# Convolution taps of a state space layer kept as 32x32 diagonal blocks and multiplied in row and column tiles

## The chip, the cores and the metric

The kernel runs on the 8 cores of one Trainium2 chip, as one launch. Every core works through the same program on its own share of the tokens and exchanges little with the others. The metric is the device time in microseconds (us) until the slowest core is done; the lower the better. A core has five engines with an instruction stream each: TensorE (matmuls; the profile writes PE, and PEld for its weight loads), VectorE (DVE), ScalarE (ACT), GpSimd (POOL) and SyncE (SP), which here issues DMAs. They work on SBUF (128 partitions); TensorE writes its results to PSUM (8 banks of 2 KB in each of 128 partitions).

## What is computed

One layer of a decoder step: a mixer (an S5 state space model beside differential attention), attention to a memory of 256 tokens, and a gated feed-forward network, over 512 prompt tokens and 8 sequences of 4 new tokens, with a model width of 1024. The change touches the output of the state space model alone:

```
def s5_mix(u, h0_re, h0_im, lam_re, lam_im, log_dt, b_re, b_im, c_re, c_im, d_skip):
    ...
    uf = u.astype(f32).reshape(b, t, N_SSM_GROUPS, SSM_GROUP)      # 32 groups of 16 channels
    lam_bar = jnp.exp(lam * dt)
    b_bar = ((lam_bar - 1.0) / lam)[..., None] * lax.complex(...b_re, ...b_im)
    bu = jnp.einsum("btgh,gph->btgp", uf.astype(jnp.complex64), b_bar)
    bu = bu.at[:, 0].add(lam_bar * h0)
    ...
    _, h = lax.associative_scan(combine, (a, bu), axis=1)          # h[t] = lam_bar * h[t-1] + bu[t]
    y = jnp.real(jnp.einsum("btgp,ghp->btgh", h, c)) + d_skip * uf
```

The channels of a group mix with each other only, so a matrix over 512 channels consists of 16x16 blocks on its diagonal.

## The kernel before

Each core has 68 tokens of its own: 64 of the prompt and one sequence of 4 new ones. Nearly all its time goes into products with weights. A weight unit of 1 MB (128 partitions x 2048 floats) is loaded by SP into a slot of a ring (L368), ScalarE rounds it to a high half `w_hi` (L437, `high_until`), VectorE computes the rest as a low half `ring_lo` (L340, `low`), and TensorE multiplies three times: high by high, low by high, high by low (L1317, L1318 and L1319 in `tokens_in`, L1332 in another helper). The order on each engine is the order in which the program is written; there is no scheduler. Engines wait for each other on named semaphores.

The S5 output is computed in blocks of CH = 4 steps. With NB = 17 blocks of 4 tokens (OB = 17 columns), the 68 tokens of a core are laid out as 4 steps x 17 blocks. A token's output has three parts: its own skip D u, the *taps* (what the inputs of the same block, d = 0 to 3 steps earlier, contribute through the state), and the state at the start of the block. The 512 channels are SF = 4 feature tiles f of 128 channels; each tile has 8 groups, and in blocks of 32 channels q = 0 to 3 there are two groups each.

- TensorE (L1545) multiplies `b0` with the powers in `c_pad` and `c_out` and leaves the taps in PSUM bank 4 as [128 rows, f, d, 32 columns]: for row block q only the 32 columns of that block. It signals `fir_full`.
- ScalarE had zeroed `fir` (L625, helper at L533), an SBUF array [128, 4 tiles, 4 steps, 128 columns], and copies the four row blocks of bank 4 to the 32x32 blocks on its diagonal (L638); each copy raises `fir_out`.
- VectorE waits for `fir_out` and adds D times the identity to the taps of step 0, once for each f (L1153), raising `fir_ready`.
- TensorE, after the attention outputs (L1559 to L1563), waits for `fir_ready` and goes through f = 0 to 3. For each f it makes a burst: four matmuls of the taps, 128 x 128 channels by 68, 51, 34 and 17 columns (L1573), then 32 matmuls of the state, 128 x 32 by 17 columns in four column tiles (L1579). All are float32, and each of them is two weight loads and two matmuls in the trace. A burst is accumulated in one of the banks 5, 4, 6 and 5. Between f = 1 and 2, and between f = 2 and 3, stands a weight unit of the memory values (`mv`, 24 matmuls and 24 loads with L1317 to L1319). f = 3 waits until ScalarE has read the first result out of bank 5 (`yT`).
- ScalarE reads the attention output (L643, `o_n`), then the four S5 results. VectorE scales the attention output (L1159), TensorE transposes it (L1586).

Of the kernel before, what the change touches and what calls it, by code (L numbers as in the profile page):

```python
# [14 lines left out]
F32 = mybir.dt.float32  # L15
# [6 lines left out]
P = 128  # L22
# [81 lines left out]
def build(nc, A, O):  # L104
# [56 lines left out]
    sp = at("sp", [P, 28, CT_N], F32, SPT)  # L161
    pw = at("pw", [P, 2, 5, CT_N], F32, take(640))
# [44 lines left out]
    fir = at("fir", [P, SF, CH, P], F32, ROT)  # L207
# [49 lines left out]
    def bank(i):  # L257
        return pall[:, i, :]
# [158 lines left out]
    def _(e):  # L417
# [207 lines left out]
        zero(fir[:].rearrange("p f d c -> p (f d) c"), SF * CH).then_inc(S("zeroed"), 1)  # L625
# [7 lines left out]

        e.wait_ge(S("zeroed"), 6)
        e.wait_ge(S("fir_full"), 1)
        for q in range(4):
            rows = slice(32 * q, 32 * q + 32)
            e.activation(fir[rows, :, :, rows], bank(4)[rows, :].rearrange("p (f d c) -> p f d c", f=SF, d=CH), ACT.Copy).then_inc(S("fir_out"), 1)  # L638
# [169 lines left out]
    def _(e):  # L808
# [342 lines left out]
        e.wait_ge(S("fir_out"), 4)  # L1151
        for f in range(SF):
            e.scalar_tensor_tensor(out=fir[:, f, 0, :], in0=ident[:], scalar=par[:, SSM_D + f:SSM_D + f + 1], in1=fir[:, f, 0, :],  # L1153
                                   op0=ALU.mult, op1=ALU.add).then_inc(S("fir_ready"), 1)
# [150 lines left out]
    def _(pe):  # L1305
# [260 lines left out]
        e.wait_ge(S("fir_ready"), SF)  # L1566
        e.wait_ge(S("scans"), 1)
        e.wait_ge(S("u_own"), 1)
        for f in range(SF):
            if f == 3:  # L1570
                e.wait_ge(S("yT"), 1)
            for d in range(CH):
                mm(bank(S5_BANK[f])[:, f * T + d * OB:(f + 1) * T], fir[:, f, d, :], u_own[:, f, 0:CH - d, :].rearrange("p j b -> p (j b)"), start=d == 0, stop=False,  # L1573
                   skip_group_check=True)
            for j in range(CH):
                for r in range(2):
                    for q in range(4):
                        ct = 4 * f + q
                        ins = mm(bank(S5_BANK[f])[32 * q:32 * q + 32, f * T + j * OB:f * T + (j + 1) * OB], c_out[:, j, r, ct, :], hs[:, r, ct, :], start=False,  # L1579
                                 stop=j == CH - 1 and r == 1, skip_group_check=True)  # L1580
            ins.then_inc(S("s5_y"), 1)
            if f in (1, 2):
                memory_values(1, (f - 1,))
# [28 lines left out]
        for i in range(4):  # L1612
# [3 lines left out]
            if i == 0:  # L1616
                e.wait_ge(S("y2_sq"), 1)
                e.wait_ge(S("fir_out"), 4)
# [202 lines left out]
```

## Time and profile before

| | us |
| --- | --- |
| median of 3 runs (lowest to highest) | 353.21 (352.77 to 354.02) |
| profiled execution | 353.77 |
| its span on the slowest core (core 6) | 351.9 |
| spans of the 8 cores | 347.2 to 351.9 |
| TensorE busy | 326.5 (93% of the span) |
| VectorE busy | 261.7 (74%) |
| ScalarE busy | 209.7 (60%) |
| GpSimd busy | 9.2 (3%) |

The span runs from the first to the last instruction of core 6; the profiled execution adds 1.9 us around it. The granted clock of TensorE is between 0.990 and 0.996 of full speed on all cores. A row of the trace in time order gives the start of a group of like instructions in us from the start of the span, the time it covers, the engine, the line, the operation with what it writes and reads, the shapes and the count, and, in square brackets, the idle time of the engine just ahead with what ended it. "issue" there means that the engine waited for nothing that the profile shows. The end of a matmul is modelled, so the next group can start a little ahead of it.

### The profile page before, as it was taken

To read this page: it belongs to the slowest core of one execution; us is meant where nothing else is said; L and a number is where in the kernel's file an instruction comes from. 1 tells how busy PE (TensorE), PEld (TensorE's weight loads), DVE (VectorE), ACT (ScalarE), POOL (GpSimd) and SP (SyncE) were. 2 spreads that over 40 slices of the span, in tenths; PEclk is the share of its full clock that TensorE was granted. 3 is DMA by queue.
4 is the path that set the end of the run, shared out by engine and by line. 5 is a ranking of instruction groups with operands and counts; after the bars stand their busy time and mean duration, and the time that the engine had idled before them with its cause. 6 is when DMAs were issued, how large, how long until landed. Compare 5 with 4: busy or idle time off the path is not lost.

```text
span 351.9 us, 7347 instructions; the slowest of 8 cores (347.2 to 351.9 us)
## 1 busy us (share of the span) xinstructions
PE 326.5 (93%) x3137; PEld 299.6 (85%) x3137; DVE 261.7 (74%) x441; ACT 209.7 (60%) x292; POOL 9.2 (3%) x11
## 2 busy tenths in 40 slices
PE   1999999989999999999999988989999999999991
PEld 1999999968999889978999977989978888888860
DVE  0759999968697679971579784665998888888733
ACT  1789250747643855365677835774976666666451
POOL 4000000050000000000000000000000000000000
PEclk9999999999999999999999999999999999999997
DMA  6999302372030943889287997399999999997001
GB/s 171 307 256 370 122 13 109 129 251 103 2 121 0 215 176 115 259 258 302 86 251 289 316 326 228 106 311 331 328 333 348 339 354 324 346 345 259 0 0 32
DMA packets 14152, 75.05 MB, mean 213 GB/s; under 512 B 3500, under 2 KB 3884, under 8 KB 5928
## 3 DMA queue, kind: packets, MB, share of 16 engines
q1 hardware_dynamic: 11232, 71.38, 61.4%
q10 hardware_dynamic: 2568, 2.16, 2.2%
q0 software_dynamic: 320, 1.05, 0.9%
q8 instruction: 24, 0.39, 0.5%
q14 instruction: 8, 0.07, 0.1%
HBM read 73.73 MB, written 0.85 MB: 212 GB/s over the span
## 4 chain that ended last, share of the span: by engine, by line
PE 76%; DVE 11%; ACT 6%; issue 2%; DMA 2%; another core or an unknown queue 2%; DVEq 0%; ACTq 0%
PE pall L1317 15%; PE pall L1319 14%; PE pall L1318 14%; PE pall L1332 13%; DVE ring_lo L340 5%; PE pall L1347 3%; DMA first<-in_first 2%; PE pall L1386 2%; ACT w_hi L437 2%; PE pall L1364 1%; PE pall L1559 1%; PE pall L1594 1%; DVE y_tok L1212 1%; PE pall L1681 1%
## 5 line engine op out<-in xcount | busy, mean ns | idle before, releaser
L340 DVE TENSOR_TENSOR ring_lo<-ring,w_hi 128x2048 fp32r<-128x2048 f32 x59 | 134.0, 2285 | 25.6 <-ACT w_hi L437 25.2
L437 ACT ACTIVATE w_hi<-ring 128x2048 fp32r<-128x2048 f32 x59 | 110.7, 1908 | 6.3 <-PE pall L1332 3.3
L1317 PE MATMUL pall<-w_hi,x_hi 128*68 128x256 f32 (+2 forms) x304 | 85.9, 283 | 1.6 <-DVE ring_lo L340 1.6
L1319 PE MATMUL pall<-w_hi,x_lo 128*68 128x256 f32 (+2 forms) x304 | 85.3, 281 | 0.0
L1318 PE MATMUL pall<-ring_lo,x_hi 128*68 128x256 f32 (+2 forms) x304 | 85.1, 280 | 0.0
L1317 PEld LDWEIGHTS pall<-w_hi,x_hi 128*68 128x68 f32 (+2 forms) x304 | 44.5, 146 | 4.3 <-DVE ring_lo L340 2.1
L1318 PEld LDWEIGHTS pall<-ring_lo,x_hi 128*68 128x68 f32 (+2 forms) x304 | 44.3, 146 | 1.5
L1319 PEld LDWEIGHTS pall<-w_hi,x_lo 128*68 128x68 f32 (+2 forms) x304 | 44.3, 146 | 0.8 <-issue 0.2
L770 ACT ACTIVATE sil<-pall,small 68x256 f32<-68x256 f32 x11 | 5.2, 470 | 26.2 <-PE pall L1319 26.2
L1332 PE MATMUL pall<-x_hi,w_hi 128*128 128x256 f32 x96 | 19.4, 284 | 0.0
L1332 PE MATMUL pall<-x_hi,ring_lo 128*128 128x256 f32 x96 | 19.2, 282 | 0.0
L1332 PE MATMUL pall<-x_lo,w_hi 128*128 128x256 f32 x96 | 19.2, 281 | 0.0
L1317 PE MATMUL pall<-w_hi,mn_hi 128*128 128x256 f32 x64 | 18.6, 290 | 0.6 <-DVE ring_lo L340 0.6
L1317 PE MATMUL pall<-w_hi,hT_hi 128*68 128x512 f32 x44 | 17.4, 396 | 1.6 <-DVE hT_lo L823 1.6
L1332 PE MATMUL pall<-mn_hi,w_hi 128*128 128x256 f32 x64 | 18.3, 286 | 0.1
L1319 PE MATMUL pall<-w_hi,mn_lo 128*128 128x256 f32 x64 | 18.0, 282 | 0.0
L1318 PE MATMUL pall<-ring_lo,mn_hi 128*128 128x256 f32 x64 | 18.0, 281 | 0.0
L1332 PE MATMUL pall<-mn_lo,w_hi 128*128 128x256 f32 x64 | 18.0, 281 | 0.0
L1332 PE MATMUL pall<-mn_hi,ring_lo 128*128 128x256 f32 x64 | 17.9, 280 | 0.0
L1319 PE MATMUL pall<-w_hi,hT_lo 128*68 128x512 f32 x44 | 17.3, 394 | 0.0
L1318 PE MATMUL pall<-ring_lo,hT_hi 128*68 128x512 f32 x44 | 17.3, 392 | 0.0
L1386 PE MATMUL pall<-first 128*128 128x128 f32 x50 | 8.4, 337 | 7.5 <-DMA first<-in_first 7.5
(323 smaller groups left out, 646.8 us busy)
## 6 DMA issues: line engine op xcount, KB each, us to landing
ring<-in_w_units SPq DMA_DIRECT2D x61, 1024.0 KB, 10.1
xn<-in_x_win ACTq DMA_DIRECT2D x2, 516.0 KB, 9.5
xn<-in_x_win SPq DMA_DIRECT2D x2, 516.0 KB, 12.2
m_raw<-in_mem_win SPq DMA_DIRECT2D x1, 1024.0 KB, 24.9
mkT_s<-in_mem_k_cache SPq DMA_DIRECT2D x1, 1024.0 KB, 7.2
mv_s<-in_mem_v_cache SPq DMA_DIRECT2D x1, 1024.0 KB, 10.5
consts<-in_consts SPq DMA_DIRECT2D x1, 640.0 KB, 17.1
ring<-in_w_first ACTq DMA_DIRECT2D x2, 256.0 KB, 10.7
```

What stands on the lines that cost most here:

```text
L340: e.tensor_tensor(ring_lo[r][:], ring[r][:], high(n)[:].bitcast(F32), ALU.subtract).then_inc(S("w_lo"), 1)
L437: e.activation(high(u)[:], ring[place[u]][:], ACT.Copy).then_inc(S("w_hi_ready"), 1)
L770: e.activation(sil[:, p % 2, :], bank(2 + 2 * (p % 2))[0:T, 0:256], ACT.Silu, scale=col(C_RS + 3, rows=T)).then_inc(S("sil"), 1)
L1212: e.scalar_tensor_tensor(out=y_tok[:, half], in0=zg[:, half], scalar=col(C_RS + 2 * i, rows=T), in1=y_tok[:, half], op0=ALU.mult, op1=ALU. ...
L1317: mm(out, x_h, wh[:, cols], start=first, stop=False)
L1318: mm(out, x_h, wl[:, cols], start=False, stop=False)
L1319: return mm(out, x_l, wh[:, cols], start=False, stop=last)
L1332: ins = mm(out, wt[:, cols], x[part][:, k, :], start=k == 0 and s_, stop=k == KT - 1 and t_)
L1347: ins = mm(out, wt[:, cols], x[part][:, k, :], start=k == 0 and s_, stop=k == KT - 1 and t_)
L1364: ins = mm(bank(4 + q)[:, r * NB:(r + 1) * NB], b4[rows, r, f, d, :], uT[rows, f, CH - 1 - d, :], start=d == 0, stop=d == CH - 1)
L1386: mm(bank(b)[:, 0:P], ones[:], ones[:], start=True, stop=True)
L1559: mm(bank(7)[0:OWN, cols], pT[:, h, k, :], v_tok[:, k, cols], start=k == 0, stop=k == 3)
```

## The change

The taps stay as small blocks. `fir` becomes [128 rows, f, d, 32 columns], as bank 4 has them, a quarter of its size. ScalarE no longer zeroes it and no longer copies the diagonal blocks; the semaphore `fir_out` goes, also at L1617. VectorE builds a 32-column identity for each row block by adding the two halves of a constant (`eye32`), multiplies it with D (`skip`), waits for `fir_full` itself, copies the taps of steps 1 to 3 from bank 4, adds `skip` to those of step 0 in the same pass that takes them from PSUM, and raises `fir_ready` once. TensorE multiplies every tap in four matmuls of 32 x 32, one for each row block q, into the 32 PSUM partitions of that block: 16 matmuls for each f in place of 4. The sums are the same but for the zeros that are no longer multiplied.

```diff
-    fir = at("fir", [P, SF, CH, P], F32, ROT)
+    fir = at("fir", [P, SF, CH, 32], F32, ROT)
...
+    eye32 = sp[:, 18:20].rearrange("p a b -> p (a b)")
+    skip = sp[:, 20:28].rearrange("p a b -> p (a b)").rearrange("p (f c) -> p f c", f=SF)
...
         e.wait_ge(S("scans"), 1)
-        zero(fir[:].rearrange("p f d c -> p (f d) c"), SF * CH).then_inc(S("zeroed"), 1)
...
-        e.wait_ge(S("zeroed"), 6)
-        e.wait_ge(S("fir_full"), 1)
-        for q in range(4):
-            rows = slice(32 * q, 32 * q + 32)
-            e.activation(fir[rows, :, :, rows], bank(4)[rows, :].rearrange("p (f d c) -> p f d c", f=SF, d=CH), ACT.Copy).then_inc(S("fir_out"), 1)
...
-        e.wait_ge(S("fir_out"), 4)
-        for f in range(SF):
-            e.scalar_tensor_tensor(out=fir[:, f, 0, :], in0=ident[:], scalar=par[:, SSM_D + f:SSM_D + f + 1], in1=fir[:, f, 0, :],
-                                   op0=ALU.mult, op1=ALU.add).then_inc(S("fir_ready"), 1)
+        done(add(eye32, stack[:, 0:32], stack[:, 32:64]))
+        done(mul(skip, eye32.unsqueeze(1).broadcast_to([P, SF, 32]), par[:, SSM_D:SSM_D + SF].unsqueeze(2).broadcast_to([P, SF, 32])))
+        e.wait_ge(S("fir_full"), 1)
+        taps = bank(4).rearrange("p (f d c) -> p f d c", f=SF, d=CH)
+        e.tensor_copy(fir[:, :, 1:CH], taps[:, :, 1:CH])
+        add(fir[:, :, 0], taps[:, :, 0], skip).then_inc(S("fir_ready"), 1)
...
-        e.wait_ge(S("fir_ready"), SF)
+        e.wait_ge(S("fir_ready"), 1)
...
             for d in range(CH):
-                mm(bank(S5_BANK[f])[:, f * T + d * OB:(f + 1) * T], fir[:, f, d, :], u_own[:, f, 0:CH - d, :].rearrange("p j b -> p (j b)"), start=d == 0, stop=False,
-                   skip_group_check=True)
+                for q in range(4):
+                    rows = slice(32 * q, 32 * q + 32)
+                    mm(bank(S5_BANK[f])[rows, f * T + d * OB:(f + 1) * T], fir[rows, f, d, :], u_own[rows, f, 0:CH - d, :].rearrange("p j b -> p (j b)"),
+                       start=d == 0, stop=False, skip_group_check=True)
...
-                e.wait_ge(S("fir_out"), 4)
```

The order of TensorE's instructions at the bursts, before: a row is one matmul of the program (two in the trace) with its line, what it writes and reads, and the rows and columns of its operand; here from the attention outputs of the last head to the burst of f = 1.

```order
L1562 MATMUL pall<-d_v,pT_s 4x128 x2
L1563 MATMUL pall<-v_new,pT_s 4x128
L1573 MATMUL pall<-u_own,fir 128x68 [waits u_own,scans,fir_ready]
L1573 MATMUL pall<-u_own,fir 128x51
L1573 MATMUL pall<-u_own,fir 128x34
L1573 MATMUL pall<-u_own,fir 128x17
L1579 MATMUL pall<-hs,c_out 32x17 x32
```

The same place on TensorE with the change, whose L1572 is the line of the taps and L1578 that of the state.

```order
L1559 MATMUL pall<-d_v,pT_s 4x128 x2
L1560 MATMUL pall<-v_new,pT_s 4x128
L1572 MATMUL pall<-u_own,fir 32x68 [waits u_own,scans,fir_ready]
L1572 MATMUL pall<-u_own,fir 32x68 x3
L1572 MATMUL pall<-u_own,fir 32x51 x4
L1572 MATMUL pall<-u_own,fir 32x34 x4
L1572 MATMUL pall<-u_own,fir 32x17 x4
L1578 MATMUL pall<-hs,c_out 32x17 x32
```

Each burst has 48 matmuls in place of 36, or 192 loads and matmuls in the trace in place of 144; nothing stands at another place in the order.

VectorE before, around the writes of `fir`, between the low halves of two weight units.

```order
L340 TENSOR_TENSOR ring_lo_64<-ring_50,w_hi_78 128x2048 [waits w_hi_ready]
L1132 MEMSET m_rstd 128x32 [waits mk_own]
L1153 SCALAR_TENSOR_TENSOR fir<-consts,first,fir 128x128 [waits fir_out]
L1153 SCALAR_TENSOR_TENSOR fir<-consts,first,fir 128x128 x3
L340 TENSOR_TENSOR ring_lo_65<-ring_51,w_hi_80 128x2048 [waits w_hi_ready]
L1137 TENSOR_SCALAR small<-small 68x4 [waits o_ss]
```

VectorE at the same place with the change; `sp` holds `eye32` and `skip`, and `pall` is PSUM.

```order
L342 TENSOR_TENSOR ring_lo_64<-ring_50,w_hi_78 128x2048 [waits w_hi_ready]
L1127 MEMSET m_rstd 128x32 [waits mk_own]
L815 TENSOR_TENSOR sp<-consts 128x32
L812 TENSOR_TENSOR sp<-sp,first 128x128 [waits dve_own]
L1150 COPY fir<-pall 128x4x96 [waits fir_full,dve_own]
L815 TENSOR_TENSOR fir<-pall,sp 128x4x32
L342 TENSOR_TENSOR ring_lo_65<-ring_51,w_hi_80 128x2048 [waits w_hi_ready]
L1132 TENSOR_SCALAR small<-small 68x4 [waits o_ss]
```

Four additions behind a wait for ScalarE have become two small preparations, which wait for nobody, and two reads of PSUM behind a wait for TensorE.

## Rows read from the trace of the kernel before

**Rows 1.** The page: busy us (part 1), a queue (3), the chain (4).

```profile
PE 326.5 (93%) x3137; PEld 299.6 (85%) x3137; DVE 261.7 (74%) x441; ACT 209.7 (60%) x292; POOL 9.2 (3%) x11
...
q8 instruction: 24, 0.39, 0.5%
...
PE 76%; DVE 11%; ACT 6%; issue 2%; DMA 2%; another core or an unknown queue 2%; DVEq 0%; ACTq 0%
```

**Rows 2.** Time order, TensorE, core 6: start, us, line, tiles, count, idle.

```profile
162.15 1.07 PE L1573 MATMUL pall<-u_own,fir 128*128 128x68 f32 x8
163.15 0.74 PE L1579 MATMUL pall<-hs,c_out 128*32 128x17 f32 x64
...
164.81 0.74 PE L1579 MATMUL pall<-hs,c_out 128*32 128x17 f32 x64
165.48 0.38 PE L1317 MATMUL pall<-w_hi,mn_hi 128*128 128x256 f32 x1
...
168.42 0.96 PE L1573 MATMUL pall<-u_own,fir 128*128 128x68 f32 x8
169.31 0.50 PE L1579 MATMUL pall<-hs,c_out 128*32 128x17 f32 x36
170.12 0.43 PE L1579 MATMUL pall<-hs,c_out 128*32 128x17 f32 x28 [0.31 <-issue]
170.48 0.39 PE L1317 MATMUL pall<-w_hi,mn_hi 128*128 128x256 f32 x1
...
174.99 0.47 PE L1586 MATMUL pall<-consts,o_n 68*128 68x68 f32 x4
```

**Rows 3.** Time order, ScalarE and VectorE of core 6.

```profile
154.57 2.41 ACT L638 ACTIVATE fir<-pall 32x512 f32<-32x512 f32 x4
...
157.01 1.14 DVE L1153 SCALAR_TENSOR_TENSOR fir<-consts,first,fir 128x128 f32<-128x128 f32 x4 [2.19 <-ACT fir L638]
...
162.32 0.27 ACT L643 ACTIVATE o_n<-pall 68x128 f32<-68x128 f32 x1 [5.33 <-PE pall L1563]
...
165.47 2.29 DVE L340 TENSOR_TENSOR ring_lo<-ring,w_hi 128x2048 fp32r<-128x2048 f32 x1 [7.31 <-ACT w_hi L437]
...
169.81 0.69 DVE L1159 TENSOR_TENSOR o_n<-pall,small 68x512 f32<-68x512 f32 x1
...
173.63 0.47 ACT L583 ACTIVATE mv_tok<-pall,small 128x256 f32<-128x256 f32 x1 [2.39 <-PE pall L1319]
```

**Rows 4.** Time order, TensorE of core 7, burst of f = 2.

```profile
168.75 0.43 PE L1579 MATMUL pall<-hs,c_out 128*32 128x17 f32 x28 [0.60 <-issue]
```

**Rows 5.** DMA view, queue 8: 161.0-161.1, 167.7-167.8, 171.3-171.4, 179.6-179.8 (packets, MB, share).

```profile
q8 instruction: 1, 0.02, 54.9%
...
q8 instruction: 1, 0.02, 55.5%
...
q8 instruction: 1, 0.02, 75.4%
...
q8 instruction: 1, 0.02, 34.4%
```

**Rows 6.** Time order, TensorE of core 6, attention scores (L1499).

```profile
118.08 0.28 PE L1332 MATMUL pall<-mn_hi,ring_lo 128*128 128x256 f32 x1
118.29 1.93 PE L1499 MATMUL pall<-kT,qT 64*64 64x512 f32 x8
```

**Rows 7.** Line view, L1499 and L1579: shortest/median/longest ns, first to last start.

```profile
L1499 PE MATMUL pall<-kT,qT x16: 589/589/640, 118.3 to 127.4; 64*64 64x512 f32 x16
...
L1579 PE MATMUL pall<-hs,c_out x256: 183/183/204, 163.1 to 174.9; 128*32 128x17 f32 x128
```

**Rows 8.** Windows: us, PE, PEld, DVE, ACT, POOL (count), clock, DMA share, GB/s.

```profile
162.00:167.70 5.70, 5.70 (x164) 5.44 (x163) 2.23 (x2) 5.36 (x13) 0.00 (x0) 1.00 0.98 328
167.70:172.00 4.30, 3.99 (x92) 3.84 (x91) 3.92 (x14) 3.54 (x5) 0.00 (x0) 1.00 0.34 123
```

**Rows 9.** SP's waits: line <- releaser: total us, count, longest.

```profile
SPq L368 <- PE pall L1319: 175.4, 38, 23.1
```

## The prediction

> **What bounds the kernel now.** I read the page's busy shares and chain first, then the stretch around the convolution taps in time order, engine by engine. TensorE is busy 93% of the span and has 76% of the chain [rows 1]. None of its idle time lies ahead of the taps: the row at 162.15 names no wait [rows 2]. So the taps cost what TensorE spends on them, and not what ScalarE and VectorE spend on making them: TensorE reaches L1573 at 162.15, while VectorE's last four writes of `fir` began at 157.01 and took 1.14 us [rows 3], some 4 us earlier.
>
> On TensorE the four feature tiles f = 0 to 3 are bursts of L1573 (the taps) and L1579 (the carried state): f = 0 and 1 follow each other from 162.15, then 48 loads and matmuls of a `mv` unit, then f = 2 at 168.42, another such unit from 170.48, and f = 3; the bursts end at 174.99 with the transposes of L1586 [rows 2]. That end, 12.84 us after 162.15, is what I move; what follows starts from TensorE's results (below).
>
> Inside f = 2 there is a hole: 36 matmuls of L1579, 0.31 us "issue", then 28 more [rows 2]. On core 7 the same hole stands ahead of the same 28, with 0.60 us [rows 4]. It is tied to a place in the program, not to data. The page has a queue "instruction" with 24 packets of together 0.39 MB, 16 KB each; 3137 loads and 3137 matmuls over 24 packets are 261 each, and at 62 bytes (0.39 MB over 6274) a packet holds about 256 [rows 1]. On core 6 one such packet starts between 167.7 and 167.8 and takes 0.89 us (55.5% of 16 engines' 0.1 us), and the next between 171.3 and 171.4 [rows 5]. The first ends near 168.66 and TensorE goes on at 170.12, 1.46 us later. I read the hole as TensorE having run out of instructions.
>
> **The change part by part.** ScalarE loses the zeroing of `fir` and four copies (2.41 us from 154.57), all of it ahead of a 5.33 us wait for TensorE that ends at 162.32 [rows 3]. Worth nothing. VectorE loses the 1.14 us of L1153 and gets a 32-column addition, a 128-element product, a copy of 384 elements from PSUM and a 128-element addition. By L1159, 0.69 us for 512 elements from PSUM, the copy is about 0.55, the others 0.2 to 0.35 each by L1153's 0.29 (1.14 / 4) [rows 3]: 1.4 us. VectorE is idle from 154.82 (157.01 less its wait of 2.19), so they end near 156.3, 5.8 us before 162.15. If that cover were gone each 0.1 us would count, but nothing here takes it away. The wait for `fir_full` moves from ScalarE to VectorE; it was met by 154.57, when ScalarE's copies began behind it, and the work behind it, the low half at 165.47, waits 7.31 us for ScalarE anyway [rows 3]. Taking away the fourth wait for `fir_out` at the `y_ss` matmuls is worth nothing, it was long met.
>
> TensorE: each feature tile had 4 taps in 8 loads and 8 matmuls; now 16 in 32 and 32. Before, a block takes 1.00 us for f = 0 and 1 (162.15 to 163.15) and 0.89 for f = 2 and 3 (168.42 to 169.31) [rows 2]. After, four tiles, one per 32 rows and columns, may run side by side. Price per column: 8 records of 512 columns on two 64-row tiles take 1.93 us, 0.589 to 0.640 each [rows 6, 7], so they run two at a time, in steps of 0.43 us ((1.93 - 0.64) / 3), 0.84 ns a column. So 68 columns take 57 ns, 51 take 43; the 34 and 17 I put at 35, as in L1579, where 64 records, four column tiles side by side, start within 0.56 us (0.74 less the last one's 0.18) [rows 2, 7]. Two passes: 2 x (57 + 43) + 4 x 35 = 0.34 us, and 0.11 until L1579 can start (a record of 0.18 less the 0.07 by which L1579 now starts ahead of a block's end, 1.07 against 1.00): **0.45 us**. Entering a small tile mode from a full one costs 0.09: L1332 starts at 118.08 and L1499 0.21 later [rows 6], against 0.12 between full matmuls (24 from 165.48 to 168.42); f = 2 and 3 pay it. Gross gain 2 x 0.55 + 2 x 0.35 = 1.8 us, and 2.1 with the 0.31 us hole.
>
> These tiles write one PSUM bank at the same time. So do the two row tiles of L1499, in different partitions, and they overlap [rows 6]. The Trainium skill (TensorEngine Tiling (Array Packing), Restrictions and Gotchas) says that different row tiles cannot access the same PSUM bank simultaneously; the trace does not bear that out for different partitions, and what it would give is a rival below.
>
> **Instructions.** Now the hole. A tile's burst grows from 144 to 192 instructions and runs faster. Counting back 256 from the hole: 72 of L1579, 16 of L1573, 48 and a wait in the `mv` unit, so 119 in L1579 of f = 1: that block begins 144 + 16 + 9 = 169 instructions after 162.15. Nothing ahead of 162.15 changes on TensorE, so in the new program the same boundary stands 169 - 64 = 105 into L1579 of f = 0, and the next one 23 + 192 + 41 later: after 40 of the 48 in the first `mv` unit.
>
> First boundary: reached at 162.15 + 0.45 + 105/128 x 0.66 = 163.14. Its packet starts between 161.0 and 161.1 and takes 0.88 us [rows 5]; with the same 1.46 it is usable near 163.4. TensorE waits 0.26 us. Then 0.12 for the rest of f = 0, 1.11 for f = 1 and 40/48 of 2.94 us (165.48 to 168.42): second boundary at 167.1.
>
> Second packet: in the trace its block was entered at 164.86 (9 of 128 into L1579 of f = 1) and the packet came 2.9 us later. When is it there now, with entry at 163.4? Early end: like the packet after the hole, 1.2 us after 170.12: usable at 163.4 + 1.2 + 0.9 + 1.46 = 167.0, no wait. Late end: at the same time as before, 170.12, because the DMA queues are 98% busy from 162 to 167.7 and 34% after [rows 8], the packet came just as they emptied, and the weight loads in them are the same. The same lag of 2.9 us gives 168.65. I take **169.8**, nearest to the late end, since only the quick packet found idle queues.
>
> From there: 8/48 of the unit 0.49, f = 2 with 0.09 + 0.45 + 0.66 = 1.20, the second unit 2.94, f = 3 1.20: 5.83 us. The bursts end at 175.63 instead of 174.99: **0.65 us later** (0.64, to the nearest 0.05); 0.96 at the late end, 0.51 earlier at the same lag, 2.06 earlier at the early end (167.1 + 5.83).
>
> Does it pass through? ScalarE's `mv_tok` at 173.63 had waited 2.39 us for TensorE [rows 3], so ScalarE stops no shift of up to 2 us either way; the weight loads are issued as TensorE frees slots (38 of SP's waits, 175.4 us, end with L1319 [rows 9]) and move along. I pass it one to one. The profiled execution took 353.77 us with a span of 351.9 on core 6; 353.77 + 0.65 = 354.4. That execution lies 0.56 above the median of the runs, so the forecast is 353.21 + 0.65 = **353.9**.
>
> **The rivals.** *Instructions in time*: the second packet is early and only the 0.26 us remain. For it: on 171.3 a packet needed only 1.2 us. Against: the queues are full in this stretch. 353.2 - 2.06 = 351.2. The Trainium skill (Runtime: NRT & Kernel Launch, Instruction fetch mechanics) says that crossing a 16 KiB block boundary is mostly hidden; the holes of 0.31 to 0.60 us do not agree, and by it the time would be 350.9. *In between*: the lag of 2.9 us holds, 352.7. *A second late packet*: the boundaries after that lie at f = 3's first taps and, 256 later, near the end of L1594's 64. The last one's packet came in the trace between 179.6 and 179.8 [rows 5], usable near 182.2; L1594 would now need it near 179.6. If it stays there TensorE loses 2.6 us; if it follows its block, which is entered once the queues are no longer full (34% after 167.7 [rows 8]), nothing. Midway 1.3: 355.2. *Row tiles one after another* (slower; the change does not do what it says): a block takes 4 x 0.34 + 0.11 = 1.47 us; in f = 0 and 1 that hides in the wait for the second packet, in f = 2 and 3 it adds 2.0 to the forecast: 355.9. Rows 6 speak against it. It decides from 0.65 us a block, where f = 2 and 3 bring the loss over 1.06.
>
> **How the numbers follow.** A measurement of this kernel can tell about 0.3%, 1.06 us, from no change. Chances: forecast with the packet between 169.2 and 170.2: 0.47, of it 0.40 within 0.3% and 0.07 slower. In between: 0.14 (0.05 faster, 0.09 same). In time: 0.15, faster. Second late packet: 0.16 (0.02 same, 0.14 slower). Row tiles in series: 0.08, slower. Together faster 0.20, same 0.51, slower 0.29. The range leaves out half of "in time" below, the series and the worst of the second late packet above, some 0.2 in all: 351.2 to 355.4.
>
> **What would show it.** Right: a block of taps of about 0.45 us; "issue" idle time of 0.2 to 0.7 us inside the state matmuls of f = 0, and of some 2.7 us in the first `mv` unit after about 20 of its 24 matmuls; none in f = 2; L1586's transposes near 13.5 us after the first taps. Wrong: no idle time there and a faster kernel; taps in steps of one tile; or the hole at another place, which would mean that it is not the count of instructions.

## The result and the profile after

| | before | after |
| --- | --- | --- |
| median, us (15 runs each, on the same chips) | 354.13 | 356.53 |
| ratio with 95% interval | | 1.0085 [1.0067, 1.0104] |
| profiled execution, us | 353.77 | 358.06 |
| spans of the 8 cores, us | 347.2 to 351.9 | 349.5 to 356.3 |
| from the first taps to the first transpose, 8 cores, us | 12.57 to 13.12 | 15.27 to 17.76 |

The kernel is about 3.0 us slower by the ratio (0.85% of 354.13), where 0.65 was predicted; 356.53 lies outside the range of 351.2 to 355.4. Ratios, here and below, are taken from the fast executions alone and against the kernel before on the same chip, because in some executions and on some chips one die or all cores are granted a lower clock (there the kernel before takes 361 to 363 us), and a comparison that was mostly of that kind has medians only.

The page of the kernel after, from core 4: busy us, the queue of the instructions, the shares of the chain. They answer to [rows 1].

```profile
PE 329.2 (92%) x3233; PEld 301.7 (85%) x3233; DVE 261.8 (73%) x441; ACT 205.7 (58%) x287; POOL 9.1 (3%) x11
...
q8 instruction: 25, 0.41, 0.5%
...
PE 74%; DVE 11%; ACT 6%; issue 3%; DMA 3%; another core or an unknown queue 2%; SPq 0%; DVEq 0%; ACTq 0%
```

TensorE has 96 more matmuls, as the change says, yet it is busy 2.7 us longer (core 4 after, core 6 before) although the taps became cheaper. Where that comes from is seen in time order, TensorE of core 6 after (L1572 the taps, L1578 the state, L1314 to L1316 the memory values, L1585 the transposes); it answers to [rows 2].

```profile
161.89 0.31 PE L1572 MATMUL pall<-u_own,fir 32*32 32x68 f32 x7
...
162.00 0.49 PE L1572 MATMUL pall<-u_own,fir 32*32 32x68 f32 x25
162.42 0.64 PE L1578 MATMUL pall<-hs,c_out 128*32 128x17 f32 x52
163.87 0.31 PE L1578 MATMUL pall<-hs,c_out 128*32 128x17 f32 x12 [0.81 <-issue]
164.11 0.52 PE L1572 MATMUL pall<-u_own,fir 32*32 32x68 f32 x32
164.56 0.74 PE L1578 MATMUL pall<-hs,c_out 128*32 128x17 f32 x64
165.23 0.38 PE L1314 MATMUL pall<-w_hi,mn_hi 128*128 128x256 f32 x1
...
170.99 0.58 PE L1316 MATMUL pall<-w_hi,mn_lo 128*128 128x256 f32 x1 [3.13 <-issue]
...
172.14 0.82 PE L1572 MATMUL pall<-u_own,fir 32*32 32x68 f32 x32
172.88 1.06 PE L1578 MATMUL pall<-hs,c_out 128*32 128x17 f32 x64
173.87 0.58 PE L1314 MATMUL pall<-w_hi,mn_hi 128*128 128x256 f32 x1
...
178.53 0.52 PE L1572 MATMUL pall<-u_own,fir 32*32 32x68 f32 x32
178.99 0.74 PE L1578 MATMUL pall<-hs,c_out 128*32 128x17 f32 x64
179.65 0.47 PE L1585 MATMUL pall<-consts,o_n 68*128 68x68 f32 x4
```

A block of taps lasts 0.45 us (164.11 to 164.56), against 1.00 and 0.89 before. The hole in f = 2 is gone. Two others have come: 0.81 us after 52 of the 64 matmuls of f = 0, and 3.13 us in the first `mv` unit after 20 of its 24. And behind the long hole everything is slower: the taps of f = 2 take 0.74 us (172.14 to 172.88), and the second `mv` unit 4.66 us (173.87 to 178.53), where before both units took 2.94. The windows of core 6 after say why (us, busy of PE, PEld, DVE, ACT, POOL with counts, granted clock, DMA share, GB/s).

```profile
164.00:168.50 4.50, 3.85 (x128) 3.56 (x123) 2.86 (x6) 4.47 (x4) 0.00 (x0) 1.00 0.92 341
168.50:171.00 2.50, 0.01 (x1) 0.01 (x1) 2.26 (x9) 0.49 (x2) 0.00 (x0) 0.94 0.28 105
171.00:177.00 6.00, 6.00 (x114) 5.70 (x115) 1.74 (x1) 2.46 (x3) 0.00 (x0) 0.50 0.03 8
178.60:180.00 1.40, 1.40 (x101) 1.32 (x100) 0.00 (x0) 0.70 (x2) 0.00 (x0) 1.00 0.36 35
```

From 171 to 177 the granted clock is 0.50, the lower level of 1.2 GHz; by 178.6 it is back at 2.4. The packet of instructions that TensorE had waited for starts between 168.5 and 168.6 (DMA view of core 6, queue 8, that tenth of a microsecond; it answers to [rows 5]):

```profile
q8 instruction: 1, 0.02, 54.9%
```

It takes 0.88 us (54.9% of 16 engines' 0.1), and TensorE resumes 1.6 us after its end. Its block had been entered at 163.87, 4.6 us ahead, and it came as the weight transfers ran out (the DMA engines are 0.92 busy until 168.5 and 0.28 after).

Two kernels without holes, found below, give the bursts alone: 12.32 us with the large taps, 10.62 with the small ones. With them core 6 goes from 12.84 to 17.76 us so: -1.70 (the tiles), -0.52 (the old hole, 0.31, and 0.21 lost around it), +3.94 (the new holes), +3.20 (the lower clock and the restarts): +4.92. From the first transpose to the end it is 176.9 us before and 176.4 after, so the shift goes through. Over the eight cores the second hole is 2.03 to 3.13 us, the granted clock goes to 0.50 at its end or soon behind it on each, and what comes on top of the holes is 1.64 to 3.31 us. The way from the first taps to the first transpose grows by 2.3 to 4.9 us; core 6, on which the prediction was worked out, has the most.

### The profile page after: what moved, and what is told of

It is laid out like the page before. It is cut to its first block, busy times and chain, and to the rows that moved or that the text cites. A ratio compares the mean times of both kernels' runs of the same rounds, so it can differ in the third digit from the quotient of the medians.

```text
span 356.3 us, 7533 instructions; the slowest of 8 cores (349.5 to 356.3 us)
## 1 busy us (share of the span) xinstructions
PE 329.2 (92%) x3233; PEld 301.7 (85%) x3233; DVE 261.8 (73%) x441; ACT 205.7 (58%) x287; POOL 9.1 (3%) x11
## 4 chain that ended last, share of the span: by engine, by line
PE 74%; DVE 11%; ACT 6%; issue 3%; DMA 3%; another core or an unknown queue 2%; SPq 0%; DVEq 0%; ACTq 0%
PE pall L1314 15%; PE pall L1316 14%; PE pall L1315 14%; PE pall L1329 13%; DVE ring_lo L342 5%; DMA xn<-in_x_win 3%; PE pall L1344 2%; ACT w_hi L439 2%; PE pall L1361 1%; PE pall L1556 1%; PE pall L1593 1%; DVE y_tok L1209 1%; PE pall L1679 1%; PE pall L1677 1%
## 5 line engine op out<-in xcount | busy, mean ns | idle before, releaser
L1314 PE MATMUL pall<-w_hi,x_hi 128*68 128x256 f32 (+2 forms) x304 | 85.9, 283 | 1.7 <-DVE ring_lo L342 1.6
L1316 PE MATMUL pall<-w_hi,x_lo 128*68 128x256 f32 (+2 forms) x304 | 85.4, 281 | 0.0
L1314 PEld LDWEIGHTS pall<-w_hi,x_hi 128*68 128x68 f32 (+2 forms) x304 | 44.5, 146 | 4.3 <-DVE ring_lo L342 2.1
L1316 PEld LDWEIGHTS pall<-w_hi,x_lo 128*68 128x68 f32 (+2 forms) x304 | 44.3, 146 | 0.6
L1316 PE MATMUL pall<-w_hi,mn_lo 128*128 128x256 f32 x64 | 19.2, 300 | 2.0 <-issue 2.0
L1314 PE MATMUL pall<-w_hi,mn_hi 128*128 128x256 f32 x64 | 19.6, 306 | 0.7 <-DVE ring_lo L342 0.7
L1315 PE MATMUL pall<-ring_lo,mn_hi 128*128 128x256 f32 x64 | 18.9, 296 | 0.0
L1314 PE MATMUL pall<-w_hi,hT_hi 128*68 128x512 f32 x44 | 17.4, 395 | 1.6 <-DVE hT_lo L818 1.6
L1316 PE MATMUL pall<-w_hi,hT_lo 128*68 128x512 f32 x44 | 17.3, 394 | 0.0
L1329 PEld LDWEIGHTS pall<-x_hi,ring_lo 128*128 128x128 f32 x96 | 15.5, 197 | 0.0
```

The costliest lines, as they stand in the source:

```text
L1314: mm(out, x_h, wh[:, cols], start=first, stop=False)
L1315: mm(out, x_h, wl[:, cols], start=False, stop=False)
L1316: return mm(out, x_l, wh[:, cols], start=False, stop=last)
L1329: ins = mm(out, wt[:, cols], x[part][:, k, :], start=k == 0 and s_, stop=k == KT - 1 and t_)
```

## The experiments

Theory (the *fetch theory* of the expectations below): TensorE runs out of instructions at one boundary after another, some 256 apart, because their packets wait while weight loads fill the DMA engines, and a long idle stretch then costs a second time, by the clock. The packets have a queue of their own, q8, and the weight loads go by q1; the page counts both as shares of the same 16 DMA engines. Rivals: the place belongs to the data or to the tiles; the small tiles themselves bring down the clock (*tile theory*); the weight loads have nothing to do with a packet's delay (*lag theory*); the half of the change on ScalarE and VectorE counts.

**The count of instructions moved.** At the start of the program TensorE spends time on ten matmuls of ones. In the kernel after eight of them and 58 small ones are 56 matmuls more, 224 loads and matmuls in the trace; in the kernel before, nine and 33 are 128 more.

```diff
-        keep_busy(7, 10)
+        keep_busy(7, 8)
+        for i in range(58):
+            mm(bank(7)[32 * (i % 4):32 * (i % 4) + 32, 0:17], ones[:, 0:32], ones[:, 0:17], start=True, stop=True)
```

> The changed kernel with 56 small matmuls more at TensorE's start (224 loads and matmuls, in place of the time of two of the ten warm-up matmuls there), so that every block of 256 instructions ends 224 instructions earlier in the program, which is 32 later in the next: the ends now lie at 200 and 456 from the first taps, in the state matmuls of f = 1's taps and in f = 2's, in place of 168 and 424. Fetch theory: holes at those two places, of 0.6 to 2.4 and 1.1 to 2.0 us, none in the mv unit; if both stay under 2 us the clock keeps its higher level and the kernel is 2 to 4 us faster than the changed one. Tile theory: the clock falls after f = 1 or f = 2 as before, the time does not change.

> The kernel before (full 128x128 taps, no small tiles for them) with 32 small matmuls more at TensorE's start (128 loads and matmuls, in place of one warm-up matmul), so that its blocks of 256 end at 41 and 297 from the first taps: the second one lies 9 instructions into the first mv unit, where TensorE comes 1.9 us sooner after the first. Fetch theory: a hole of 2.6 to 4.4 us there, the hole in f = 2 gone, TensorE's clock at its lower level for some 6 us behind it, which costs 2 to 3 us: the kernel before becomes 4 to 7 us slower, without any of the change. Tile theory, and every theory by which the change's own work is what costs: no change to within 0.3%.

Time order, TensorE: after with 224 more, core 4.

```profile
164.89 0.80 PE L1574 MATMUL pall<-u_own,fir 32*32 32x68 f32 x28 [2.85 <-issue]
```

Before with 128 more, core 4.

```profile
166.33 0.39 PE L1318 MATMUL pall<-ring_lo,mn_hi 128*128 128x256 f32 x1 [0.61 <-issue]
```

The same kernel, core 7.

```profile
169.80 0.39 PE L1318 MATMUL pall<-ring_lo,mn_hi 128*128 128x256 f32 x1 [2.39 <-issue]
```

Counted in loads and matmuls from the first taps, the holes of the kernel after stand at 169 and 424 and the one before at 423. With 224 more the second stands at 201, in the taps of f = 1; the first, which that puts ahead of the bursts, is not seen, and the one expected at 456 is seen on core 7 alone (0.39 us). With 128 more in the old kernel the hole stands at 295, in the first `mv` unit. Both moved by what was put ahead, within one: the place is a count of instructions. The sizes were forecast badly. With 224 more the hole is 1.75 to 3.40 us, where 0.6 to 2.4 was expected. In the old kernel, where a hole of 2.6 to 4.4 us was to cost 4 to 7 us, seven cores wait only 0 to 1.03 us and one 2.39, and the time hardly changed; a boundary in that place alone does not make a long hole. On core 7 the time beyond base (12.32 us) and hole is 1.82 us, on the others 0.25 to 0.28: a long hole is followed by slow work with the large taps too. The medians were 363.48 and 361.75 us beside 361.28.

**The hole alone.** In the kernel before, GpSimd writes a small tile 17 or 33 times, one after the other, once two S5 results are out, and TensorE waits for it in the first `mv` unit. No instruction of TensorE is added.

```diff
+        e.wait_ge(S("s5_y"), 2)
+        for i in range(16):
+            e.memset(key_row[:], 0).then_inc(S("idle_own"), 1)
+            e.wait_ge(S("idle_own"), i + 1)
+        e.memset(key_row[:], 0).then_inc(S("idle"), 1)
...
+                    if n == 2 and k == 6:
+                        e.wait_ge(S("idle"), 1)
```

> The kernel before, in which TensorE waits after 18 of the 24 matmuls of the first mv unit for GpSimd, which writes a small array 17 times, one after the other, from the end of f = 1 on. Nothing is left out. This makes a hole of about 3 us in the same place as in the changed kernel, without instructions being late and without small tiles. If idle time of that length is what lowers the granted clock, the matmuls behind it take 0.41 us in place of 0.28 for some 6 us, and the way from the first taps to the transposes grows by the hole and some 2.9 us more, to 18 to 19 us. If late instructions or the tiles do it, the matmuls behind the hole take 0.28 and the way grows by the hole alone, to about 15.5.

> As the run with the wait for GpSimd in the first mv unit of the kernel before, with 33 small writes in place of 17: those 17 took 0.17 us each and left a hole of only 0.52 us, after which the matmuls kept 0.28. 16 more make it some 3.2 us. Nothing is left out. If idle time of that length lowers the granted clock: 0.41 us a matmul behind it, for some 6 us, and the way from the first taps to the transposes longer than the hole explains by some 2.9 us. If not: 0.28 behind it, the way longer by the hole alone.

With 17 writes the hole was only 0.5 us, where 3 was expected; 33 gave the size of the real one. Time order and a window of TensorE, with 17, core 6.

```profile
167.81 0.39 PE L1324 MATMUL pall<-w_hi,mn_hi 128*128 128x256 f32 x1 [0.52 <-POOL key_row L811]
...
168.00:170.00 2.00, 2.00 (x70) 1.97 (x71) 1.76 (x9) 1.54 (x4) 0.00 (x0) 1.00 0.09 17
```

With 33, core 2.

```profile
169.21 0.39 PE L1324 MATMUL pall<-w_hi,mn_hi 128*128 128x256 f32 x1 [3.05 <-POOL key_row L811]
...
172.00:174.00 2.00, 2.00 (x10) 2.00 (x11) 0.00 (x0) 0.69 (x2) 0.00 (x0) 0.50 0.00 0
175.00:176.00 1.00, 1.00 (x11) 1.00 (x10) 0.00 (x0) 0.00 (x0) 0.00 (x0) 1.00 0.00 0
```

After 0.5 us idle the clock stays at 1.00, and 0.27 to 0.59 us are lost beyond the hole. With 3.03 to 3.05 us idle the granted clock goes to 0.50 on every core, and 1.65 to 4.29 us are lost beyond it. So neither the small tiles nor the late instructions are needed for the slow stretch, idle time of TensorE is enough. The one execution took 356.81 us, 3.5 above the median of the kernel before on that chip (353.34), much like the change.

**The work of ScalarE and VectorE alone.** The large taps stay, and ScalarE still zeroes `fir`; VectorE takes the blocks from PSUM and adds the skip, ScalarE's four copies go.

```diff
-            e.activation(fir[rows, :, :, rows], bank(4)[rows, :].rearrange("p (f d c) -> p f d c", f=SF, d=CH), ACT.Copy).then_inc(S("fir_out"), 1)
...
+        for q in range(4):
+            rows = slice(32 * q, 32 * q + 32)
+            e.tensor_copy(fir[rows, :, 1:CH, rows], taps[rows, :, 1:CH])
+            add(fir[rows, :, 0, rows], taps[rows, :, 0], skip[rows]).then_inc(S("fir_ready"), 1)
```

> Half of the change alone: the full 128x128 taps and TensorE as before, ScalarE still zeroes them, but VectorE takes the eight pieces (two for each 32-row block) from PSUM with the skip added in the same pass, and ScalarE's four copies and the wait for them go. By every theory of mine this is worth nothing, since taps are ready 4 us before TensorE comes for them: within 0.3% of the kernel before, the hole in f = 2 as before. If the move of that work to VectorE is what slows the changed kernel, it shows here as 2 to 3 us.

362.19 against 362.56 us, 0.9992 [0.9951, 1.0033]; the hole of the kernel before stands where it stood, with 0 to 0.94 us. That half is worth nothing that can be measured.

**Weight loads held back.** If the packets wait for weight loads, fewer loads ahead of the bursts must take the holes away. `s5_y` counts the bursts that TensorE has done. First (*all held* in the table below), `mv` 2 and `mq` 0 to 2 wait for the third burst, in both kernels:

```diff
+        e.wait_ge(S("s5_y"), 3)
         for n in range(UNIT["mv", 2], UNIT["mq", 3]):
             load_unit(n)
```

> The changed kernel, with SyncE waiting for the end of the burst of f = 2 before it loads the units mv 2, mq 0 and mq 1 (three loads of 1 MB that are issued at 153.7, 154.1 and 162.3 and not used before 187), so that the DMA queues are idle from about 159 to 168. Nothing is left out. Fetch theory (TensorE's instructions come in blocks of 256; a block's packet waits behind the weight loads, and the hole that follows is what lowers the granted clock): the packets start about 1.2 us after the block ahead of them is entered, as they do after 171 where the queues are idle; the holes in f = 0 (0.8 us) and in the first mv unit (3.1 us) shrink to under 0.3 us each, TensorE's clock stays at its higher level through 170 to 178, the bursts take about 11.3 us from the first taps to the transposes, 6.4 less than the changed kernel's 17.8, and the time is 350.5 to 352.5, some 2 us under the kernel before. Tile theory (the 32x32 tiles themselves lower the clock, and the hole is only beside it): matmuls of 0.41 us after the taps as before, the time within 1 us of the changed kernel. Lag theory (a packet's delay does not hang on the weight loads): holes as they were, no change.

> The kernel before with the same hold of three weight loads. Fetch theory: only the hole of 0.3 us inside f = 2 goes, so 0.3 us less, which is within 0.3% of no change; this is the price of the hold itself, to be set against the run of the changed kernel with the hold. If the hold has a price of its own (units that then come too late for ScalarE at 187), it shows here as idle time of ScalarE ahead of the high halves of mv 2 and mq 0, 1 to 3 us. Lag theory: the hole of 0.3 us stays.

The small taps with the loads held back, time order, TensorE, core 4.

```profile
160.42 0.32 PE L1573 MATMUL pall<-u_own,fir 32*32 32x68 f32 x7
...
161.61 0.52 PE L1573 MATMUL pall<-u_own,fir 32*32 32x68 f32 x32
162.06 0.74 PE L1579 MATMUL pall<-hs,c_out 128*32 128x17 f32 x64
...
165.76 0.52 PE L1573 MATMUL pall<-u_own,fir 32*32 32x68 f32 x32
166.22 0.74 PE L1579 MATMUL pall<-hs,c_out 128*32 128x17 f32 x64
...
171.04 0.47 PE L1586 MATMUL pall<-consts,o_n 68*128 68x68 f32 x4
...
193.91 0.47 PE L1627 MATMUL pall<-consts,y_tok 68*128 68x68 f32 x4 [2.46 <-DVE y_tok L1210]
```

Its window over the place where the two holes stood, same core.

```profile
163.00:170.00 7.00, 7.00 (x148) 6.68 (x151) 5.58 (x14) 6.79 (x8) 0.00 (x0) 1.00 0.30 90
```

And the large taps with the same wait, core 4.

```profile
162.71 1.06 PE L1574 MATMUL pall<-u_own,fir 128*128 128x68 f32 x8
...
175.04 0.47 PE L1587 MATMUL pall<-consts,o_n 68*128 68x68 f32 x4
```

No hole, the clock at 1.00, DMA at 0.30: the same instructions in the same order, and the bursts take 10.62 us (171.04 less 160.42). The packet for the place of the long hole starts 1.9 us after the first taps (between 162.3 and 162.4), where it started 6.6 us after them in the changed kernel (168.5 less 161.89). The large taps have no hole either and take 12.33 us here, 12.32 to 12.33 over the cores. **Inside the bursts, the tiles alone give 1.70 us.** Yet both kernels are slower than before (366.81 and 368.48 us beside 361.28), which I had not forecast: now the loads come late, and with them the gain rows `g_rows`, for which VectorE's `y_tok` and so TensorE wait, 2.46 us above. Four other ways to hold them were tried, to pay less. The second:

```diff
-        for n in range(UNIT["mv", 2], UNIT["mq", 3]):
-            load_unit(n)
...
         e.wait_ge(S("s5_y"), SF)
...
-        for n in range(UNIT["mq", 3], UNIT["mo", 1]):
+        for n in range(UNIT["mv", 2], UNIT["mo", 1]):
             load_unit(n)
```

> The changed kernel with SyncE holding the weight units mv 2 to mq 2 until the bursts are over, and loading the two gain rows (g_rows) ahead of them; in the first form of the hold the gain rows stood behind 4 MB of weights and TensorE waited 1 to 7 us for the residual that needs them, near 195. Nothing is left out. Fetch theory: no hole in the bursts, the clock at its higher level there, 11.2 to 11.6 us from the first taps to the transposes, no wait for the residual near 195; 1.3 to 2.0 us less than the kernel before (ratio 0.994 to 0.997), 4 to 5 less than the changed kernel had against it. Tile theory: slower than the kernel before by 2 to 3 us, as the changed kernel was. If holding the loads costs later (units late for ScalarE after 180), there is a wait of ScalarE for a DMA and the gain is smaller.

> The kernel before with the same second form of the hold. Fetch theory: the hole of 0.3 to 0.6 us inside f = 2 goes, no other difference: 0 to 0.6 us less, not to be told from no change (ratio 0.998 to 1.0). Set against the changed kernel with this hold, it gives the worth of the small tiles alone: 1.5 to 1.8 us by the forecast's 0.55 and 0.35 a tile.

Here the gain rows go first and all held units behind them. Bursts without holes again (10.62 us on seven cores and 10.98 on one; 12.32), but `mv` 2 lands late and the ratios are 1.015 [1.01, 1.0201] and 1.0245 [1.0198, 1.0291]. Third (*`mq` held*), `mv` 2 at its old time, and only the three `mq` units wait; beside the two the changed kernel itself, on the same chip:

```diff
-        for n in range(UNIT["mv", 2], UNIT["mq", 3]):
+        load_unit(UNIT["mv", 2])
+        e.wait_ge(S("s5_y"), 3)
+        for n in range(UNIT["mq", 0], UNIT["mq", 3]):
             load_unit(n)
```

> The changed kernel with a smaller hold: mv 2 is loaded when it was (153.7), only mq 0, mq 1 and mq 2 wait for the end of the burst of f = 2 (about 168 here). The two earlier holds issued five to seven loads of 1 MB at once, which share the queues and all land late (mv 2 issued at 174.6, landed 187.0, and ScalarE waited 5.2 us for it). Nothing is left out. Fetch theory: the second packet finds idle queues, no hole in the first mv unit, at most 0.5 us in f = 0, the clock at its higher level, 11.2 to 11.8 us from the first taps to the transposes; ScalarE does not wait for mv 2 and mq 0; 1 to 2 us less than the kernel before on the same chip (ratio 0.994 to 0.997), 4 to 5 less than the changed kernel. Tile theory: slower than the kernel before by 2 to 3 us.

> The kernel before with the same smaller hold. Fetch theory: the hole in f = 2 goes, 0.3 to 0.6 us; 0 to 0.6 us less than the kernel before (ratio 0.998 to 1.0). Its distance to the changed kernel with this hold is the worth of the small tiles alone, 1.5 to 1.8 us.

> The changed kernel as it is, on the chip of the other three runs, so that the holds are compared with it there. All theories: 2 to 4 us slower than the kernel before (ratio 1.006 to 1.010). Fetch theory also: holes of 0.3 to 1.6 us in f = 0 and 2 to 3.2 us in the first mv unit, 0.41 us a matmul behind the second one on every core where it is 2 us or more.

On this chip the change alone gives 1.0065 [1.0044, 1.0086]; with the loads held 0.9988 [0.997, 1.0006], and the old taps with the loads held 1.0001 [0.9975, 1.0026]. So the wait gives back what the change lost, but no gain is left, where 1 to 2 us were expected. The bursts are 12.32 to 12.33 us on all cores with the large taps; with the small ones 10.62 on four and 11.27 to 13.68 on the other four. On all eight `mv` 2 is still being loaded when the first packet starts; on the four with a hole the packet starts only 0.2 to 1.2 us ahead of the first taps, on the others 1.8 to 3.1. Time order, TensorE, core 2, small taps:

```profile
163.45 0.31 PE L1580 MATMUL pall<-hs,c_out 128*32 128x17 f32 x12 [1.42 <-issue]
...
180.51 0.35 PE L1595 MATMUL pall<-yT,ring 128*128 128x96 f32 x1 [1.73 <-issue]
```

The second row is the next boundary, after the bursts: the held loads (on core 2 issued from 170.5 to 173.5, the last landed at 184.9) fill the DMA engines there, and four of the eight cores have a hole of 0.6 to 1.7 us at it. Fourth, a *strict order*, each load behind the landing of the one ahead:

```diff
-        for n in range(UNIT["mv", 2], UNIT["mq", 3]):
-            load_unit(n)
...
         e.wait_ge(S("s5_y"), SF)
+        load_unit(UNIT["mv", 2])
+        e.wait_ge(*loaded(UNIT["mv", 2]))
...
+        load_unit(UNIT["mq", 0])
+        e.wait_ge(*loaded(UNIT["mq", 0]))
-        for n in range(UNIT["mq", 3], UNIT["mo", 1]):
+        for n in range(UNIT["mq", 1], UNIT["mo", 1]):
             load_unit(n)
```

> The changed kernel with the held weight units one at a time: mv 2 once all bursts are over, mq 0 when mv 2 has landed and the gain rows are issued, mq 1 when mq 0 has landed. Earlier forms of the hold let several units share the queues, so that the first came late, and the packet for the end of L1593's matmuls too (a hole of 1.5 to 1.7 us there on two cores of the smaller hold). Nothing is left out. Fetch theory: 10.6 us from the first taps to the transposes on every core, as on 15 of 16 cores of the first two holds; no hole in L1593's matmuls, no wait for mv 2 or the gain rows; 176.4 us from the transposes to the end, as in the kernel before; so 2.1 to 2.5 us less than the kernel before (ratio 0.993 to 0.995). If the gain of the small tiles (12.32 - 10.62 = 1.70 us) is taken back by something later, the way from the transposes to the end is longer than 176.4 on all cores and the ratio is 0.998 to 1.0.

> The kernel before with the same staggered hold: 12.3 us from the first taps to the transposes on every core, 0.6 us less than without; 176.4 us from there to the end; ratio 0.997 to 0.999. The distance between the two runs is the worth of the small tiles, 1.7 us or 0.5%, if all of it reaches the end.

Small taps, core 2, time order, TensorE:

```profile
203.77 1.03 PE L1628 MATMUL pall<-consts,y_tok 68*128 68x68 f32 x5 [11.99 <-DVE y_tok L1211]
```

The ratios are 1.0257 [1.0222, 1.0292] with the small taps and 1.033 [1.0302, 1.0358] with the large ones. I had expected the holes to go at little cost; they went (10.62 to 10.71 and 12.32 us), but `mq` 0, issued at 178.7 behind the gain rows, had not landed before 191.9, and TensorE pays for it later, in the 11.99 us above. Fifth, only `mq` 1 and 2 wait:

```diff
-        for n in range(UNIT["mv", 2], UNIT["mq", 3]):
+        for n in range(UNIT["mv", 2], UNIT["mq", 1]):
+            load_unit(n)
+        e.wait_ge(S("s5_y"), 3)
+        for n in range(UNIT["mq", 1], UNIT["mq", 3]):
             load_unit(n)
```

> The changed kernel with one load of 1 MB less in the bursts: only mq 1 (and mq 2 behind it, which waits for its slot anyway) waits for the end of the burst of f = 2; mv 2 and mq 0 are loaded when they were. mq 1 was issued at 162.3 on core 6 and landed at 171.4, to be used at 194; here it lands near 174, ahead of the gain rows as before. Nothing is left out. Fetch theory: without mq 1 the other two land some 2 to 3 us sooner, the second packet starts near 165.3 in place of 168.5, the hole in the first mv unit is 0 to 1.0 us in place of 2.0 to 3.7, the clock stays at its higher level, the first hole stays (0 to 1.6 us); 10.6 to 12.3 us from the first taps to the transposes, 176.4 from there to the end; ratio 0.995 to 0.999. If the tiles' gain is taken back behind the bursts even where nothing there is late, the way from the transposes to the end is longer than 176.4.

> The kernel before with mq 1 held in the same way. Fetch theory: no hole in f = 2, 12.32 us from the first taps to the transposes, 176.4 from there to the end; 0.3 to 0.7 us less than the kernel before (ratio 0.998 to 0.9995). The distance to the changed kernel with mq 1 held is the tiles' gain of 1.70 us less what is left of the first hole.

Small taps: 360.29 against 361.13 us, **0.9962 [0.9929, 0.9994]**, the one kernel whose interval lies below 1; large taps: 0.9987 [0.9954, 1.0021]. The bursts take 10.80 to 11.64 us, with 0 to 0.81 us of holes, and 12.32 to 12.47. Between the two medians (360.29 and 361.09) lie 0.8 us, about half of the 1.70. This is the best of five tries, its interval nearly reaches 1, and the two intervals overlap: that a gain arrives at the end is likely, not shown.

| bursts, us over the cores | small taps | large taps |
| --- | --- | --- |
| loads as they were | 13.28 to 17.76 (two profiles) | 12.57 to 13.12 |
| all held | 10.62 to 10.67 | 12.32 to 12.33 |
| `mq` held | 10.62 to 13.68 | 12.32 to 12.33 |
| strict order | 10.62 to 10.71 | 12.32 to 12.33 |
| `mq` 1 and 2 held | 10.80 to 11.64 | 12.32 to 12.47 |

In four of the five pairs that hold loads the small taps have the shorter median (by 1.7, 3.6, 3.0 and 0.8 us), and in the third pair, `mq` held, the medians are the same. So the change is worth 1.70 us inside the bursts where instructions arrive in time, and no run shows the whole of it as a gain over the kernel before; as the change was made, the instructions come late.

## Why the prediction was wrong, step by step

- **The place of the taps and ScalarE's and VectorE's part** was right. VectorE's four new operations run from 154.80 to 156.07 on core 6, 1.27 us for the 1.4 estimated, 5.8 us ahead of the first taps; the kernel with that half alone shows no difference.
- **A block of 0.45 us** was right (0.45 in f = 1 and 0.46 in f = 3; 0.53 in f = 0, whose first records overlap the attention's last), and the gross gain of 1.8 us is 1.70. The tiles of four row blocks do run side by side into one PSUM bank. The Trainium skill (TensorEngine Tiling (Array Packing), Restrictions and Gotchas) says that different row tiles cannot access one bank simultaneously; these blocks do not agree with it, each row tile having its own 32 partitions here. The rival of tiles in series, 1.47 us a block, is out.
- **The places of both holes** were right: after 52 of 64 matmuls (105 of 128 instructions) in f = 0, after 20 of 24 in the `mv` unit, and the old one in f = 2 gone. Moving the count moved them.
- **Their sizes** were low: 0.26 us forecast and 0.81 measured on core 6 (0 to 1.64 over the cores), 2.7 and 3.13 (2.03 to 3.13). The term that was mis-sized is the second packet's time: 169.8 was taken for its use, 7.65 us after the first taps, and TensorE resumed 9.10 after them. The entry of its block was later by the larger first hole, and the packet, starting at 168.5, came only when the weight loads ran out. The late end of the prediction had that rule, but set its time from the trace of before. "Instructions in time" and "in between" are out. The Trainium skill (Runtime: NRT & Kernel Launch, Instruction fetch mechanics) calls the crossing of a block mostly hidden; where loads fill the DMA engines it cost up to 3.68 us here, on core 2 of the changed kernel beside the held ones.
- **The step that failed** is "From there: 8/48 of the unit 0.49, f = 2 [...] 1.20, the second unit 2.94, f = 3 1.20: 5.83 us". It runs the work behind the hole at the speed of before and puts the cost of a lower clock at nothing. Measured from the resumption to the transposes: 8.66 us (170.99 to 179.65). The rest of the unit took 1.15, f = 2 1.73, the second unit 4.66, f = 3 1.12. The granted clock had gone to its lower level, 0.50, and these 2.83 us beyond the 5.83 are the larger part of what was missed on core 6 (4.92 measured less 0.64 forecast is 4.28; the other 1.45 is the later resumption). The forecast had put 2.7 us of idle time on an engine that had none of that length in the bursts before, and had not asked what the clock does after it. The Trainium skill (TensorE: Matmul & The Clock Gate, Part 1) says that the array's clock is gated to 1.2 GHz when it is idle; the trace agrees, with 0.50 from 171 to 177.
- **The passing on one to one** was right: 176.9 us from the transposes to the end before, 176.4 after. *A second late packet* was none of it: the profile after has no hole at f = 3's first taps and the longest other "issue" wait of core 6 is 0.7 us in the attention (L1556), ahead of the bursts.

## What to carry to other kernels

More and smaller instructions are not free on an engine whose instructions come by the same DMA engines as its data: count them between the boundaries, see what the DMA engines do at each, and look for "issue" idle time in the profile. Price an idle stretch of TensorE not by its length alone; look up in the trace what the granted clock does after one of that length, and if none is there, let the range hold both cases. And a gain that is lost in a neighbouring stall may be had by moving the loads, but a held load has a next reader: here four of five ways to hold them gave as much back or more, and only the smallest came out ahead, by 0.4% with an interval that nearly reaches no change.

## What was not expected of the hardware

A hole of nearly the same length is not always followed by the lower clock. Kernel after, on the chip of its second profile, core 0, time order and windows:

```profile
167.12 0.38 PE L1316 MATMUL pall<-w_hi,mn_lo 128*128 128x256 f32 x1 [2.39 <-issue]
...
167.00:170.00 3.00, 2.88 (x109) 2.69 (x110) 2.86 (x6) 2.10 (x2) 0.00 (x0) 1.00 0.12 34
170.00:173.00 3.00, 3.00 (x114) 2.84 (x112) 0.64 (x1) 0.83 (x3) 0.00 (x0) 1.00 0.02 5
```

Core 3 of the same execution:

```profile
169.63 0.39 PE L1316 MATMUL pall<-w_hi,mn_lo 128*128 128x256 f32 x1 [2.01 <-issue]
...
170.00:173.00 3.00, 3.00 (x105) 2.78 (x104) 2.86 (x6) 2.46 (x3) 0.00 (x0) 0.60 0.10 27
```

2.39 us idle and the clock stays at 1.00; 2.01 us idle and it falls, with 1.64 us lost beyond the hole against 0.27. I had expected slow matmuls on every core with 2 us or more in this run; two of the eight (core 0 with 2.39 and core 1 with 2.31 us) have none. Shorter holes differ in the same way: one of 1.42 us was followed by the fall (core 2, small taps with `mq` held) and one of 1.75 us was not (core 7, small taps with 224 instructions more). Wherever the longest hole of a core between its first taps and its first transpose is over 0.2 us, what is lost beyond its holes is either 0.2 to 0.6 us or at least 1.6. What decides between them was not settled. The time from a block's entry to its packet is as uneven: 4.6 us under the weight loads and 1.1 us for the next block on core 6 after, entered at 170.99, when the DMA engines were nearly idle. That the packets wait for the loads is shown by holding the loads back; by what rule the queues are served was not tried.
